# First stage of a streaming encoder layer: modulation weights in four scale and shift pairs, x scaled before it is turned, projections begun after the first pair

### What does this kernel compute?

```python
def layer(x, c, ...):
    mod = jax.nn.silu(c) @ w_mod + b_mod            # w_mod: 1024 x 3072
    shift, scale, gate = jnp.split(mod, 3, axis=-1)
    hn = rms_norm(x, g_norm) * (1.0 + scale[:, None]) + shift[:, None]
    u = hn @ w_in                                   # w_in: 1024 x 5192
    xa, za, q, k, v, zb, iq, ik, iw = jnp.split(u, IN_OFFSETS, axis=-1)
    ...                                             # conv + RG-LRU; indexer, top-k, attention
    y = jnp.concatenate([ya, yb], axis=-1) @ w_out
    return x + gate[:, None] * y, ...
```

### Which lines change?

The 2048 columns come as four pairs, each of 256 scale and 256 shift columns. A shift block is made on TensorE with `w_mod` as the stationary operand and two moving columns, so that it lands as columns at once; the scale columns of all pairs are summed on VectorE, and then over the partitions by TensorE with `ones`. Each pair's `mod` is taken, applied to its two blocks of `x_t`, and its two blocks are projected, while the next pair is summed. x is scaled in place by VectorE and turned with an identity. GpSimd makes `h_lo` of blocks 1, 3, 5 and 7. Both first column groups of `w_in` are loaded before the pairs 1 to 3, and the softplus of `lru_lambda` moves behind the blocks.

```diff
-MOD_CHUNKS = 8
-MOD_CH = 2 * D // MOD_CHUNKS
-DVE_CHUNKS = (3, 4)
-PE_CHUNKS = tuple(m for m in range(MOD_CHUNKS) if m not in DVE_CHUNKS)
-DVE_COLS = slice(MOD_CH * DVE_CHUNKS[0], MOD_CH * (DVE_CHUNKS[-1] + 1))
+MOD_PAIRS = 4
+MOD_CH = D // MOD_PAIRS
 EARLY_TILES = (0, 1, 2, 3)
 LATE_TILES = (4, 5, 6, 7, 8)
-POOL_LOW = (2, 5)
+POOL_LOW = (1, 3, 5, 7)
...
-    x_diags = z.take("x_diags", [P, NT, P], F32)
-    mod_rows = z.take("mod_rows", [P, 2 * D], F32)
-    mod_acc = z.take("mod_acc", [P, 2, MOD_CH * len(DVE_CHUNKS)], F32)
-    w_mod_raw = at("w_mod_raw", [P, KT, 2 * D], F32, zone_h)
+    mod_acc = z.take("mod_acc", [P, MOD_PAIRS, 2, MOD_CH], F32)
+
+    w_shift = [at(f"w_shift{m}", [P, KT, MOD_CH], F32, zone_h + nbytes([P, 2, TP], F32) * m) for m in range(MOD_PAIRS)]
+    w_scale = [at(f"w_scale{m}", [P, KT, MOD_CH], F32, zone_h + nbytes([P, KT + 2 * m, TP], F32)) for m in range(MOD_PAIRS)]
...
-            def load_mod(m):
-                cols = slice(MOD_CH * m, MOD_CH * (m + 1))
-                sp.dma_start(w_mod_raw[:, :, cols], w_mod[:, :, cols]).then_inc(wmod_in[m], 16)
-
-            load_mod(0)
-            load_mod(1)
+            def load_pair(m):
+                sp.dma_start(w_scale[m][:, :, :], w_mod[:, :, D + MOD_CH * m:D + MOD_CH * (m + 1)]).then_inc(scale_in[m], 16)
+                sp.dma_start(w_shift[m][:, :, :], w_mod[:, :, MOD_CH * m:MOD_CH * (m + 1)]).then_inc(shift_in[m], 16)
+
+            load_pair(0)
...
             for i in range(NT):
                 n = tile_at(i)[1]
                 sp.dma_start(x_in[0:n, i, :], row_slice(x_rows, i)).then_inc(x_in_s[i], 16)
-                if i == 3:
-                    load_mod(2)
-            for m in range(3, MOD_CHUNKS):
-                load_mod(m)
             load_w(0, IK, 72)
+            load_w(J_IQ, IQ)
+            for m in range(1, MOD_PAIRS):
+                load_pair(m)
             for m in range(4):
-                load_w(J_IQ + m, IQ + P * m)
-                if m == 0:
+                if m > 0:
+                    load_w(J_IQ + m, IQ + P * m)
+                else:
 
                     sp.wait_ge(h_lo_done, KT - len(POOL_LOW))
...
-            act.wait_ge(vec_done, 1)
-            nc.scalar.activation(soft[:, 0, :], vec[:, V_LAM:V_LAM + 8], ACT.Abs).then_inc(soft_act, 1)
-            act.wait_ge(soft_act, 1)
-            nc.scalar.activation(soft[:, 0, :], soft[:, 0, :], ACT.Exp, scale=-1.0).then_inc(soft_act, 1)
             for i in LATE_TILES:
...
             for k in range(KT):
                 act.wait_ge(h_full, 2 * k + 2)
                 nc.scalar.activation(h_hi[:, k, :], x_t[:, k, :], ACT.Copy).then_inc(h_hi_done, 1)
+
+            act.wait_ge(vec_done, 1)
+            nc.scalar.activation(soft[:, 0, :], vec[:, V_LAM:V_LAM + 8], ACT.Abs).then_inc(soft_act, 1)
+            act.wait_ge(soft_act, 1)
+            nc.scalar.activation(soft[:, 0, :], soft[:, 0, :], ACT.Exp, scale=-1.0).then_inc(soft_act, 1)
...
-            def mod_part(m):
-
-                pe.wait_ge(wmod_in[m], 16)
-                n = PE_CHUNKS.index(m)
-                if n >= 2:
-                    pe.wait_ge(mod_rows_done, n - 1)
-                for k in range(KT):
-                    x = nc.tensor.matmul(ps[0:2, 6 + n % 2, 0:MOD_CH], silc[:, k, :],
-                                         w_mod_raw[:, k, MOD_CH * m:MOD_CH * (m + 1)],
+            def shift_part(m):
+
+                pe.wait_ge(shift_in[m], 16)
+                if m >= 2:
+                    pe.wait_ge(mod_step, 2 * m - 3)
+                for j in range(2 * m, 2 * m + 2):
+                    cols = slice(P * (j - 2 * m), P * (j - 2 * m + 1))
+                    for k in range(KT):
+                        nc.tensor.matmul(ps[:, 6 + m % 2, 2 * j:2 * j + 2], w_shift[m][:, k, cols], silc[:, k, :],
                                          start=(k == 0), stop=(k == KT - 1))
-                x.then_inc(mod_chunk, 1)
+
+            def scale_sums(m):
+
+                pe.wait_ge(mod_acc_step, 16 * (m + 1))
+                for j in range(2 * m, 2 * m + 2):
+                    cols = slice(P * (j - 2 * m), P * (j - 2 * m + 1))
+                    for b in range(2):
+                        c = 16 + 2 * j + b
+                        x = nc.tensor.matmul(ps[:, 6 + m % 2, c:c + 1], mod_acc[:, m, b, cols], ones[:, 0:1], start=True, stop=True)
+                x.then_inc(mod_ready, 1)
 
             def turn_x(i):
 
                 n = tile_at(i)[1]
-                pe.wait_ge(x_diag, i + 1)
+                pe.wait_ge(x_scaled, i + 1)
                 if i == 2:
                     pe.wait_ge(vec_done, 1)
                 if i >= 3:
                     pe.wait_ge(xt_read, i - 2)
                 for k in range(KT):
                     b = 2 * (i % 3) + k // 4
-                    x = nc.tensor.matmul(ps[:, b, P * (k % 4):P * (k % 4) + n], x_in[0:n, i, P * k:P * (k + 1)],
-                                         x_diags[0:n, i, 0:n], start=True, stop=True)
+                    x = nc.tensor.transpose(ps[:, b, P * (k % 4):P * (k % 4) + n], x_in[0:n, i, P * k:P * (k + 1)],
+                                            ident[0:n, 0:n])
                 x.then_inc(xt_ready, 1)
 
-            mod_part(0)
+            shift_part(0)
             pe.wait_ge(const_done, 3)
             pe.wait_ge(vec_in, 16 * 11)
             nc.tensor.transpose(ps[:, 5, 0:120], vrows[0:120, 0, :], ident[0:120, 0:120])
             nc.tensor.transpose(ps[:, 5, 120:144], vrows[0:24, 1, :], ident[0:24, 0:24]).then_inc(vec_t, 1)
-            mod_part(1)
             for i in EARLY_TILES:
                 turn_x(i)
-            mod_part(2)
+            scale_sums(0)
             for i in LATE_TILES:
                 turn_x(i)
-            for m in PE_CHUNKS[3:]:
-                mod_part(m)
-
-            pe.wait_ge(xt_read, NT)
-            pe.wait_ge(mod_acc_step, 2 * KT)
-            dve_blocks = range(DVE_COLS.start // P, DVE_COLS.stop // P)
-            for m in dve_blocks:
-                for b in range(2):
-                    cols = slice(P * m - DVE_COLS.start, P * (m + 1) - DVE_COLS.start)
-                    nc.tensor.matmul(ps[:, 0, 2 * m + b:2 * m + b + 1], mod_acc[:, b, cols], ones[:, 0:1],
-                                     start=True, stop=True)
-
-            pe.wait_ge(mod_rows_done, len(PE_CHUNKS))
-            for m in (m for m in range(16) if m not in dve_blocks):
-                x = nc.tensor.transpose(ps[:, 0, 2 * m:2 * m + 2], mod_rows[0:2, P * m:P * (m + 1)], ident[0:2, 0:2])
-            x.then_inc(mod_ready, 1)
+            shift_part(1)
...
-            pe.wait_ge(mod_step, 1)
             pe.wait_ge(w_lo_done, 2)
             for k in range(KT):
                 if k in POOL_LOW:
@@ -1538,9 +1526,14 @@
                                    ps[0:width, 3 * j + c, 0:CH], k == 0, k == KT - 1)
                         if k == KT - 1:
                             x.then_inc(set_ready, 1)
+                if k % 2 and k < KT - 1:
+                    m = (k + 1) // 2
+                    scale_sums(m)
+                    if m + 1 < MOD_PAIRS:
+                        shift_part(m + 1)
 
             pe.wait_ge(cik_in, 16)
-            pe.wait_ge(mod_step, 1)
+            pe.wait_ge(mod_step, 2 * MOD_PAIRS)
...
-            def read_mod(m):
-                n = PE_CHUNKS.index(m)
-                dve.wait_ge(mod_chunk, n + 1)
-                V.tensor_copy(mod_rows[0:2, MOD_CH * m:MOD_CH * (m + 1)], ps[0:2, 6 + n % 2, 0:MOD_CH]).then_inc(mod_rows_done, 1)
-
-            def diag_x(i):
-                V.tensor_scalar(x_diags[:, i, :], ident[:, :], rstd[:, 0, i:i + 1], None, ALU.mult).then_inc(x_diag, 1)
-
+            def add_scale(m):
+
+                dve.wait_ge(scale_in[m], 16)
+                for k in range(KT):
+                    for b in range(2):
+                        out, w = mod_acc[:, m, b, :], w_scale[m][:, k, :]
+                        if k == 0:
+                            x = V.tensor_scalar(out, w, silc[:, k, b:b + 1], None, ALU.mult)
+                        else:
+                            dve.wait_ge(mod_acc_step, 16 * m + 2 * k + b - 1)
+                            x = V.scalar_tensor_tensor(out, w, silc[:, k, b:b + 1], out, ALU.mult, ALU.add)
+                        x.then_inc(mod_acc_step, 1)
+
+            def scale_x(i):
+                n = tile_at(i)[1]
+                V.tensor_scalar(x_in[0:n, i, :], x_in[0:n, i, :], rstd[0:n, 0, i:i + 1], None, ALU.mult).then_inc(x_scaled, 1)
+
+            dve.wait_ge(silc_done, 1)
             dve.wait_ge(const_done, 3)
-            read_mod(0)
-            read_mod(1)
+            add_scale(0)
             dve.wait_ge(sq_done, len(EARLY_TILES))
             inv_rms(0, ssq[:, 0, :], rstd[:, 0, :], P, slice(0, len(EARLY_TILES)))
             for i in EARLY_TILES:
-                diag_x(i)
+                scale_x(i)
             dve.wait_ge(sq_done, NT)
```

(78 more changed lines are left out.)

### What did one profiled run look like?

One profiled execution on the slowest core, in us unless ns is written; L12 is line 12 of the kernel. 1 busy time (PEld: TensorE's weight loads), 2 busy tenths in 40 slices (PEclk: granted clock), 3 DMA queues, 4 the chain that ended last, 5 costly groups with the idle time before them and its releaser, 6 DMA issues.

```text
span 1109.6 us, 15924 instructions
## 1 busy us (share of the span) xinstructions
PE 1018.4 (92%) x5658; PEld 902.2 (81%) x5658; DVE 821.3 (74%) x1463; ACT 504.3 (45%) x845; POOL 382.5 (34%) x247
## 2 busy tenths in 40 slices
PE   5989897899999999999999996887988799999995
PEld 3679766799999999999999995666766678888873
DVE  1577699999998899999999995556766527543345
ACT  4433365421122677777765235566766524111111
POOL 0122365412111355555557461234232423222120
PEclk9989999999999999999999998899999999999998
DMA  9612001123233222222222532233331337233221
GB/s 296 201 43 68 19 1 41 40 86 110 79 99 106 60 82 82 82 71 73 82 77 90 166 122 82 67 90 95 95 96 37 97 87 237 61 116 97 78 67 57
DMA packets 128277, 100.74 MB, mean 91 GB/s; under 512 B 12176, under 2 KB 119200, under 8 KB 128224
## 3 DMA queue, kind: packets, MB, share of 16 engines
q1 hardware_dynamic: 128224, 100.04, 30.5%
HBM read 74.04 MB, written 25.99 MB: 90 GB/s over the span
## 4 chain that ended last, share of the span: by engine, by line
PE 53%; DVE 23%; issue 14%; ACT 5%; DMA 2%; SPq 1%; DVEq 1%; POOL 0%; ACTq 0%
PE ps L573 16%; PE ps L575 15%; PE ps L574 15%; DVE scores L2035 6%; DVE best L2031 5%; DVE hidden L2079 2%; PE ps L1747 2%; DVE conv L2057 2%; PE ps L1477 2%; DVE scores L1995 2%; PE ps L1462 1%; DVE pt_lo L2196 1%; ACT pt_hi L1386 1%; DVE mult L2074 1%; DMA q_raw<-q_scratch 1%
## 5 line engine op out<-in xcount | busy, mean ns | idle before, releaser
L573 PE MATMUL ps<-h_hi,w_hi 128*128 128x364 f32 (+1 forms) x984 | 326.1, 331 | 4.8 <-DVE h_lo L1933 4.1
L574 PE MATMUL ps<-h_lo,w_hi 128*128 128x364 f32 (+1 forms) x984 | 324.9, 330 | 0.0
L575 PE MATMUL ps<-h_hi,w_lo 128*128 128x364 f32 (+1 forms) x984 | 324.8, 330 | 0.0
L895 POOL TENSOR_TENSOR w_lo<-w_raw,w_hi 128x1024 fp32r<-128x1024 f32 (+1 forms) x41 | 101.4, 2474 | 318.1 <-ACT w_hi L1088 235.9
L573 PEld LDWEIGHTS ps<-h_hi,w_hi 128*128 128x128 f32 (+1 forms) x984 | 185.2, 188 | 6.5 <-issue 4.2
L574 PEld LDWEIGHTS ps<-h_lo,w_hi 128*128 128x128 f32 (+1 forms) x984 | 185.3, 188 | 1.4
L575 PEld LDWEIGHTS ps<-h_hi,w_lo 128*128 128x128 f32 (+1 forms) x984 | 185.0, 188 | 0.7
L2035 DVE MATCH_REPLACE8 scores<-best,scores 128x512 f32<-128x512 f32 (+6 forms) x204 | 172.3, 856 | 0.0
L2031 DVE MAX8 best<-scores 128x8 f32<-128x512 f32 (+6 forms) x204 | 162.8, 859 | 1.8
L2196 DVE TENSOR_TENSOR pt_lo<-ps,pt_hi 128x512 fp32r<-128x512 f32 (+2 forms) x82 | 53.5, 656 | 69.1 <-ACT pt_hi L1386 68.7
L1103 ACT ACTIVATE stage<-ps 128x364 f32<-128x364 f32 (+1 forms) x66 | 29.7, 473 | 142.9 <-PE ps L575 135.1
(11 more groups left out here) (245 smaller groups left out, 2011.1 us busy)
## 6 DMA issues: line engine op xcount, KB each, us to landing
w_raw<-in_w_in SPq DMA_DIRECT2D x40, 512.0 KB, 4.6
w_mod_raw<-in_w_mod SPq DMA_DIRECT2D x8, 1024.0 KB, 12.3
y_raw<-y_scratch SPq DMA_DIRECT2D x16, 512.0 KB, 4.2
wo_raw<-in_w_out SPq DMA_DIRECT2D x10, 512.0 KB, 5.1
q_scratch<-stage SPq DMA_DIRECT2D x8, 546.0 KB, 3.6
y_scratch<-y_a SPq DMA_DIRECT2D x8, 546.0 KB, 3.6
zb_scratch<-stage SPq DMA_DIRECT2D x8, 546.0 KB, 4.2
x_in<-in_x_prompt SPq DMA_DIRECT2D x8, 512.0 KB, 8.2
```

The costliest lines, as they stand in the source:

```text
L573: nc.tensor.matmul(out, w_part_hi, x_hi, start=first, stop=False)
L574: nc.tensor.matmul(out, w_part_hi, x_lo, start=False, stop=False)
L575: return nc.tensor.matmul(out, w_part_lo, x_hi, start=False, stop=last)
L895: pool.tensor_tensor(w_lo[:, slot, :, 0:width], w_raw[:, slot, :, 0:width], f32(w_hi[:, slot, :, 0:width]), ALU.subtract).then_inc(w_lo_do ...
```

### What were the times without the change?

| stage, from the timeline | us |
|---|---|
| first chunk of `w_mod` there, PE begins | 7.43 |
| first x tile turned from | 20.74 |
| PE on three modulation chunks in a row | 42.52 to 53.04 |
| last copy of a turned x tile (`x_t`) ends on ACT | 43.22 |
| `w_lo` of the first two column groups done on POOL | 50.67 |
| modulation taken by DVE | 56.15 |
| first projection matmul | 60.25 |

### What did the forecast say?

The end of the first projections was taken to bound the dense rest: first h_lo at 46 to 47 us, three periods of about 13.5 us, then 6 us of matmuls, near 93 against 85.2 us, 8 us later: 1115 us, range 1106 to 1123.

### What happened to the run time?

Slower: a run takes 1.4% more time than it did.

The changed kernel takes 1123.15 us (median of 4 runs, 1121.97 to 1124.31), the kernel before 1108.16 us beside it. The ratio is 1.0138 with a 95% interval of 1.0112 to 1.0165: the change makes the kernel 1.4% slower, by 15.0 us. The forecast was 1115 us in a range of 1106 to 1123 us: right in direction, about half the size, and the time lies just above the range.

The account below looks back on a forecast made before the run.

Parts of the forecast that it names:

- VectorE feeds the blocks at 11 to 14 us for each pair: Between pairs: VectorE's serial sums, applying and h_lo, plus GpSimd's hold, make each of three periods 11 to 14 us.
- The pair's 36 matmuls need only 6 us at the full clock, gaps add a little: TensorE's first projections: a pair's matmuls take 6 us; gaps may lower the clock, adding a little.
- Projections begin near 47 us: Start of the first projections: near 47 us with h and w_lo, 13 us earlier than before.
- the last copy of x_t at 41 us: End of turning x: last copy at about 41 instead of 43.2 us, inverse norms waiting behind 16 new sums.
- the scaled turning gets cheaper: Turning x on TensorE: one scaled transposition takes about half the fp32 product, so ACT's copies pace it.
- GpSimd's h_lo holds VectorE's tensor_scalar: Between pairs: GpSimd's h_lo of the odd block holds the tensor_scalar opening each sum, about 2.5 us more.
- Nothing behind the stage gives the loss back: After the first projections: the 8 us loss stays, since the next weights wait for the first set's end.
- 85.2 us, taken as the end of the projections before: End of the first projections in the kernel before, 85.2 us, against which the changed end near 93 us was set.

### Why the kernel became slower, and by more than forecast

**The main cause.** The projections begin 9.4 us sooner (50.85 instead of 60.25 us) and take 24.3 us longer (50.5 instead of 26.2 us), because the change turns one unbroken run of 144 matmuls into four quarters, and before each further quarter a round of 13.4 to 15.2 us has to be made. Three chains of nearly the same length lie beside each other in such a round. VectorE's: it applies the modulation, makes h_lo and sums the next scale columns (8.4 us), 13.4 us in all with the waits; it set the first and the third round (13.4 and 13.5 us, from h_lo to h_lo). TensorE's: shift products (6.0 us), the 36 matmuls (8.4 us) and the column sums, the eight small products that add VectorE's sums over the partitions (0.8 us); it set the middle round, 15.2 us. And a loop through TensorE, VectorE and ScalarE, since in TensorE's order the column sums of the next pair stand behind the 36 matmuls of this one, and the next 36 need them: 0.9 us of column sums, 0.4 us for taking the modulation, 3.6 us for x_t, h_hi and h_lo until TensorE starts, and 8.3 us of matmuls, 13.2 us. With VectorE's sums of three pairs and most of two shift blocks both left out, pairs still followed each other at 13.2 and 13.4 us.

**"VectorE feeds the blocks at 11 to 14 us for each pair": the number nearly right, the cause incomplete.** The forecast summed VectorE's own work and came to about 13.5 us. That chain is there: with most of the shift products of two pairs left out, the pairs were exactly 13.4 us apart and TensorE waited 3.6 us for the h_lo of two of them. But taking the 8.4 us of sums out of VectorE left the pairs 13.5 us apart, because TensorE's work of one pair (36 matmuls, a shift block, column sums) is as long. That the sum over one engine came so close is in part luck: it would have promised 8 us for leaving the sums out, which brought the end forward by 1.2 us in the trace.

**"The pair's 36 matmuls need only 6 us at the full clock, gaps add a little": wrong.** The forecast had the last pair done 6 us after its h_lo; it took 8.6 us (92.83 to 101.39 us). In the kernel before 17 of the 144 recorded matmuls are long ones of over 0.42 us, spaced 0.30 us; after, 62 are. At 0.30 - 0.17 = 0.13 us each these 45 more are about 6 us, and the four pieces of matmuls together last 6.6 us more than the one piece before. Not all of this lengthens the stage: behind the first quarter TensorE still waited 0.6 us for VectorE's sums. It counts in full in the last quarter, 2.6 us, and in part in the middle round. The windows say the same: granted clock 0.55, 0.84 and 0.76 from 60 to 90 us, where the kernel before had 0.73, 1.00 and 1.00. 0.5 is the lower level of 1.2 GHz, 1.0 the 2.4 GHz level. Ahead of each low stretch TensorE had stood idle for about 4 us, or run nothing but shift products: in a version that made all four pairs' modulation first, TensorE was busy for 8.69 of 10 us with such products and column sums, and the granted clock was 0.50. The Trainium skill (TensorE: Matmul & The Clock Gate, "HAM oscillation — how this bites in real kernels") describes this shape, short bursts between waits so that every burst starts cold. The trace agrees for the first and the last quarter, which came behind 3.95 and 4.00 us of idle time and began with 10 and 18 slow matmuls; the two in the middle began with 17 each, with shift products and not a wait ahead of them.

**"Projections begin near 47 us": 3.9 us too early.** They began at 50.85 us. First, the forecast had put the last copy of x_t at 41 us, with 16 sums ahead of the inverse norms, and it ended at 44.24 us. The norms came at 25.8 us and not, as before, at 20.4 us: VectorE copied the turned vectors ahead of its first sums, and those vectors waited for a shift block, whose columns had landed only at 10.4 us and which then took 6.96 us, 0.22 us for each of 32 instructions (the column sums of the kernel before took 1.88 us for 16, 0.12 us each). With the sums put ahead of that wait alone, everything from the last copy of x_t to the end of the stage came 5.3 us sooner and the kernel took 1119.27 us. Second, the four x_t operations of the first pair took 5.16 instead of 1.99 us beside GpSimd's first w_lo; in versions with that w_lo on VectorE they took 1.99 us. This is the smaller part, since the forecast had left 6 us from the last copy to the first matmul, and it was 6.6 us. That the scaled turning gets cheaper was right: four tiles took 5.4 us of TensorE instead of 9.0 us.

**"GpSimd's h_lo holds VectorE's tensor_scalar": right in mechanism and size, with little effect.** The two operations took 2.88 us beside GpSimd and 0.61 us with all h_lo on VectorE, 2.3 us where 2.5 us were forecast. The kernel with all h_lo on VectorE took 1119.22 us, and its stage ended 1.8 us sooner in the trace: the first round fell from 13.4 to 12.7 us and the middle one from 15.2 to 13.6 us, and the last stayed. The Trainium skill (SBUF — State Buffer, "Who interferes with whom") says that VectorE in a two-port mode and GpSimd exclude each other for a whole instruction; the trace agrees for tensor_scalar, 2.88 against 0.61 us.

**"Nothing behind the stage gives the loss back": right.** The stage ended 14.9 us later, the next VectorE stage began 15.0 us later, the kernel took 15.0 us more.

**The step that failed, and the size.** The direction was right and for the reason given: the rounds cost more than the earlier start gains. What failed are two terms of the sum. The start was put at 47 us and measured 50.85 us (+3.9 us). TensorE's own part, 6 us of matmuls for a pair and "a little" for a lower clock, was left out of the rounds and too small behind them: it measured 8.6 us in the last pair (+2.6 us), and in the middle round TensorE and not VectorE set the pace (three rounds 42.0 instead of 40.5 us, +1.5 us). Together 8.0 us. A third slip went the other way: 85.2 us, taken as the end of the projections before, is where the chain of waits leaves TensorE; the matmuls end at 86.48 us. So the stage lost 14.9 us where the forecast had 8, and this difference of 6.9 us, with the 0.9 us by which 1115 lies below 1107.9 + 8 and 0.3 us in the time before, is what separates 1115 from 1123.15 us.

**Which part of the change costs what.** With the interleaving alone undone the kernel took 1116.01 us and the stage ended at 96.8 us: 4.6 us of the 15 are the net price of the interleaving, with the earlier start that it brings already counted. 10.3 us belong to the new way of making the modulation: 64 sums of 256 columns on VectorE (four times 6.2 us) where there were 16 of 512 (0.88 and 9.36 us), ending in small products that wait on each other across two engines. The wait of the first sums for the turned vectors is still in this version; that it makes up 5.3 of the 10.3 us, as it did of the 15, is likely but wasn't tried. The order of the two parts matters; these figures hold for taking the interleaving away first. The scaled transposes shorten the turning (last copy of x_t at 37.7 instead of 43.2 us when they are put into the kernel before alone), yet alone gain nothing, 1111.38 us, since the time came back as a 5.4 us wait of TensorE for a PSUM bank. With that wait removed and the softplus moved back the kernel took 1106.87 us beside 1109.73 us, 0.3% faster than before (interval 0.1% to 0.5%).

### What carries over to other kernels?

Starting a consumer with the first quarter of its data pays only if the next quarter is made without passing through the consumer's own queue: write down the loop across all engines for one quarter, not the sum over the busiest one, and place the small products that release the producer ahead of the long run of matmuls. Where several chains have nearly the same length, leaving out one of them shows nothing; leave out two together, and look at the distance between the same instruction in successive rounds. And count what an engine's broken run costs by itself: here 45 more matmuls at the lower clock took about 6 us more, of which the 2.6 us of the last quarter certainly lengthened the stage.

### What was not expected of the hardware?

- Products with a 128x128 fp32 stationary operand and two moving columns took 0.22 us each at the start of the kernel, 0.19 and 0.13 us between the pairs and 0.12 us at their fastest (6.96, 6.01, 4.29 and 3.73 us for 32). They kept TensorE busy but didn't go with the full clock: with the interleaving undone the granted clock was 0.50 while they ran, from 50 to 70 us. The first block of 6.96 us ran under a granted clock that the windows show as 1.00; why it was slow there isn't settled.
- An fp32 turn of a 128x128 block with the identity is one instruction where the scaled fp32 product is two: four tiles took 5.4 us instead of 9.04 us.
- The attention stage varied from 215.9 to 226.1 us between kernels whose instructions there are the same, more than most effects measured here.
